# Attention values' first half as the first job, by tile and slab, under a new order table

## The chip, the cores and the metric

The kernel runs on all eight cores of one Trainium2 chip. Every core runs the same program on its own input: core c gets the rows of x up to its own 128, shifted to the end, with zero rows ahead of them, and it computes the 128 output rows of its last tile. The metric is the device time in microseconds of the slowest core.

## The reference

One hybrid block on x (1024 rows, 1024 columns). `h = RMSNorm(x) * norm_w`, and one combined projection `h @ W_in` gives q, k, v, z of attention (KA, VA, qA, zA), q, k, v, z, a, b of the delta rule (KB, VB, qB, zB, ab) and the gates.

```
ya = diff_attention(qa, ka, va, ...) * silu(za)
ob = gated_deltanet(conv(qb), conv(kb), conv(vb), ab, bb)     # causal conv of 4 taps, silu
yb = rms_norm(ob) * silu(zb)
merged = sigmoid(gate_a) * (ya @ w_up_da) + sigmoid(gate_b) * (yb @ w_up_gdn)
x = x + merged @ w_out
```

Keys and values of both branches are needed for all eight tiles of 128 rows; queries, gates and z only for the core's own tile. The delta rule goes from tile to tile through a state, so its tiles follow one another.

## The kernel before, in words

The products of the projection are made in three matmuls each: weights and h are both split into a high part (rounded to fp32r) and a low part (the rest), and high x high, high x low and low x high are added in PSUM. A **slab** is 128 rows by 512 columns of a weight (256 KB). SyncE loads slabs in order into a ring of five raw buffers. ScalarE rounds each to its high part (`split_hi`, L855), and GpSimd (the first eight, L752) or VectorE (the others, L2005) subtracts to get the low part. A slab may be loaded into a raw buffer only when the low part of the slab five before is made.

The work on TensorE is a list of **jobs** in the order `ORDER` (L88): KB0, ab, VB0, kprep0, KB1, VB1, kprep1, KA0, zB, kT0, ... , KA1, kT3, VA0, qB, ..., VA1, ..., upA. The digit behind a projection's name is the half of the tokens, 0 for tiles 0 to 3. A projection of one half (`channels`, `tokens`) has 8 slabs x 4 x 3 = 96 matmuls of 128x512; it is written slab by slab. `fill` yields after each matmul, and one yield is a **fill unit**. A job has a start in units (`plan`, L227): KB0 0 to 96, ab 96 to 128, KA0 424 to 520, KA1 550 to 646, VA0 648 to 744, qB 744 to 776, VA1 to 906.

Between the fill matmuls lie the steps of the delta rule and the transposes. The table `AT` (L99) holds for each engine and kind of step a list of places, in tenths of a unit. On TensorE the fill runs up to place // 10 and then the step is issued. On the other engines a place only orders the steps (`in_order`): each engine works its events in the order of their places, with waits on semaphores. So a step that is late holds up all that stands behind it on its engine.

**The opening.** SyncE issues x tiles 0 to 3 (512 KB each), five slabs, then tiles 4 to 7 with slabs between them, then ten small loads, then further slabs. For each tile the squares are summed on VectorE (0 and 4, L1765) or ScalarE (L873), VectorE makes the mean (L1777), GpSimd the power (`row_pow`, L762), and VectorE or ScalarE scale the rows (L1790, L1788, L888). TensorE transposes all 32 blocks of tiles 0 to 3 into eight banks (L1258), with filler matmuls on the identity between them (`keep_streaming`, L1531). ScalarE rounds each bank of four tiles into `h_hi`, times norm_w (`round_h`, L880), and VectorE makes `h_lo` (`rest_of_h`, L1796). The first job, KB0, has its first three slabs in an order of its own (`first_slabs`, L1302 and L1307), as h comes in by k. The second half of h is transposed inside KB0 at the places "PE x".

**V of the first half.** VA0 is the seventh of the eight projections that are split so. `v_tok` lies in the memory of `kv`'s first half, so the copy of its banks ("ACT v", L1168) waits until the fourth `solve` is done. PV reads `v_tok` near the end (L1468).

**Late weights.** SyncE loads the gates' and later weights as pairs of slabs (`load_late_pair`, L686), the first of them once VA0 is done. `N_EARLY` slabs use a ring of five split buffers, the others one of three.

Of the kernel before, what the change touches and what calls it, by code (L numbers as in the profile page):

```python
# [17 lines left out]
F32 = mybir.dt.float32  # L18
# [6 lines left out]
P = 128  # L25
# [4 lines left out]
HALF = 512  # L30
# [15 lines left out]
POOL_SPLITS = 8  # L46
FIRST_SLABS = 3
# [27 lines left out]
class Job:  # L75
# [3 lines left out]
    def __init__(self, kind, arg, start, units, slabs, banks):  # L79
# [9 lines left out]
ORDER = ["KB0", "ab", "VB0", "kprep0", "KB1", "VB1", "kprep1", "KA0", "zB", "kT0", "kT1", "kT2", "KA1", "kT3", "VA0", "qB", "kT7", "kT5",  # L89
         "kT4", "kT6", "qA", "qprep", "VA1", "kT8", "zA", "gate2", "yB", "pT0", "gate3", "pT1", "PV0", "upB", "PV1",  # L90
# [9 lines left out]
    "POOL lo": [613, 649],  # L100
    "POOL ab": [754],
    "POOL clear": [1321],
    "POOL kp": [2354, 4358, 8816],
    "POOL Vd": [3893, 4507, 5405, 7422],
    "POOL carry": [4141, 4441, 5123, 6085, 6790, 7123],
    "POOL s": [5138, 5358, 5443, 6012, 6717, 7063, 7253, 7375, 8205],
    "POOL late_lo": [8641, 8761, 9240, 9260, 9298, 9404, 9646, 9672, 9729, 9901, 9954, 10009, 10153, 10223, 10243, 10295, 10493, 10545,
        10808, 10896, 11102, 11251, 11307, 11373, 11541, 11620, 11688, 11767],
    "POOL own_lo": [9075],
    "POOL o_pow": [9174],  # L110
    "POOL yb_lo": [9838],
    "POOL a_pow": [10472, 10631, 10995, 11207],
# [4 lines left out]
    "ACT ab_w": [739],  # L117
    "ACT channels": [878, 914, 998, 1106, 2158, 2194, 2247, 2287, 3164, 3213, 3239, 3261, 4125, 4144, 4194, 4235],
    "ACT tap0": [949, 1033, 1141, 1189, 2229, 2268, 2454, 2724, 3275, 3648, 3682, 3708, 4168, 4214, 4315, 4474, 7748, 7770, 7866, 7899],
    "ACT tanh": [1083, 1310, 1683, 1893, 2431, 2579, 2884, 3005, 3839, 3920, 4033, 4138, 4601, 4631, 4948, 4992, 7777, 7958, 7959, 7976],  # L120
    "ACT ab": [1167, 1288],
    "ACT ab_tok": [1319],
    "ACT ab_exp": [1401],
    "ACT k_sq": [1551, 1941, 1986, 2009, 3987, 4068, 4102, 4183],
    "ACT cum": [1629],
    "ACT decays": [1916],
    "ACT kp_rows": [2320, 4294],
    "ACT kp": [2342, 4355, 8107],
    "ACT decay": [2346, 2656, 2814, 3039, 4434, 4607, 4873, 5511],
    "ACT quads": [2703, 2906, 2992, 3128, 4569, 4709, 5564, 5706],  # L130
    "ACT k_tail": [2729, 3602, 4149, 4768, 5137, 5470, 7094],
    "ACT v_in": [3324, 4082, 4340, 4902, 5350, 5741, 7648, 8502],
    "ACT Yc": [3825, 3885, 3993, 4259, 4431, 4802, 5365, 5435, 5452, 7125, 7398, 7637],
    "ACT Xd": [3871, 4464, 5440, 7510],
    "ACT Vc": [3977, 4012, 4654, 4842, 5443, 5651, 7484, 7773],
    "ACT v_new": [4047, 4356, 4971, 5227, 6257, 6867, 7908, 9000],
    "ACT s": [5118, 5134, 5178, 5371, 6378, 6408, 6452, 6489, 8084],
    "ACT s_sq": [5125, 5294, 5376, 5395, 6430, 6484, 6631, 6923, 8133],
    "ACT z": [5446, 9396],
    "ACT kT": [5478, 5500, 5539, 6522, 7787, 7841, 7952, 8043, 9186],  # L140
    "ACT v": [7358, 7386, 7418, 7448, 8978, 9044, 9139, 9162],
    "ACT own_decay": [7380],
    "ACT qB": [7733, 7755, 7757, 7779],
    "ACT q_sq": [8020],
    "ACT late_hi": [8611, 8634, 8731, 9021, 9209, 9233, 9250, 9257, 9275, 9290, 9369, 9505, 9643, 9645, 9648, 9656, 9681, 9807, 9829,
        9863, 9885, 9908, 9971, 10100, 10122, 10194, 10217, 10222, 10224, 10227, 10229, 10249, 10271, 10302, 10348, 10583, 10767, 10800,
        10866, 10888, 11071, 11148, 11187, 11211, 11236, 11260, 11307, 11488, 11511, 11566, 11589, 11612, 11635, 11658, 11682, 11705],
    "ACT own_hi": [9069],
    "ACT o_squares": [9084],
    "ACT exps": [9315, 9455, 9708, 9757, 9995, 10145, 10464, 10533],  # L150
    "ACT gate": [9640, 9949, 10668, 11048],
    "ACT yB": [9832],
    "ACT pT": [9837, 10067, 10421, 10823],
    "ACT PV": [10294, 10394, 10748, 11128],
    "ACT upB": [10326, 10371],
    "ACT o_sq": [10403, 10513, 10911, 11172],
    "ACT yA": [10759, 10925, 11139],
    "ACT yA_last": [11378],
    "ACT mT_hi": [11475, 11534, 11554, 11728],
# [2128 lines left out]
```

## Time and profile before

| | |
|---|---|
| runs | 379.26, 379.78, 408.6 us; median 379.78 us |
| the profiled execution | 379.14 us; span of its slowest core 377.3 us |
| spans of the eight cores | 373.4 to 377.3 us |
| busy, share of the span | TensorE 96%, VectorE 72%, ScalarE 61%, GpSimd 28% |
| HBM | 49.61 MB read, 133 GB/s over the span |
| instructions | 7455 |

The profiled execution is one run; its span is measured from the first to the last instruction of its slowest core, here core 1. Busy shares are means over stages with different limits. The rows further down are of core 1 where no other is named.

### The profile page before, as it was taken

How to read it: one execution, taken by the hardware profiler on the slowest of the kernel's cores; microseconds unless marked ns; L12 is line 12 of the kernel's file. 1: busy time of each engine (PE TensorE's matmuls, PEld its weight loads, DVE VectorE, ACT ScalarE, POOL GpSimd, SP SyncE). 2: the span in 40 equal slices, each digit the busy share in tenths (PEclk: the TensorE clock that was granted, in tenths of full speed). 3: DMA queues.
4: the chain of work that ended last, by engine and by line, in shares of the span. 5: the costliest groups of instructions: out<-in, count | busy, mean ns of one | idle time of the engine just before them, and what ended most of it. 6: DMA issues, size and time to landing. Idle time of an engine off the chain costs nothing.

```text
span 377.3 us, 7455 instructions; the slowest of 8 cores (373.4 to 377.3 us)
## 1 busy us (share of the span) xinstructions
PE 364.0 (96%) x2718; PEld 289.7 (77%) x2718; DVE 273.3 (72%) x691; ACT 231.5 (61%) x527; POOL 105.4 (28%) x91
## 2 busy tenths in 40 slices
PE   5799999999999999999999999999999998999986
PEld 5688668777787778888788888789888665778655
DVE  3585989569999797899867953615745279888785
ACT  2775763756856595766695262248832687996550
POOL 3463000030000215103320302530024355664652
PEclk9899999999999999999999999999999999999999
DMA  7973243522425033324715433338685388676881
GB/s 216 270 210 118 59 83 85 143 62 75 122 76 129 13 70 78 63 76 100 210 30 112 86 79 70 78 50 231 194 216 177 87 251 245 200 221 228 266 230 56
DMA packets 27307, 50.62 MB, mean 134 GB/s; under 512 B 3760, under 2 KB 4232, under 8 KB 27272
## 3 DMA queue, kind: packets, MB, share of 16 engines
q1 hardware_dynamic: 26056, 48.04, 47.6%
q10 hardware_dynamic: 1216, 2.12, 2.4%
q8 instruction: 21, 0.34, 0.4%
q14 instruction: 14, 0.11, 0.2%
HBM read 49.61 MB, written 0.54 MB: 133 GB/s over the span
## 4 chain that ended last, share of the span: by engine, by line
PE 80%; DVE 10%; DMA 4%; ACT 2%; issue 2%; POOL 0%; SPq 0%; DVEq 0%; ACTq 0%
PE PS L1360 8%; PE PS L1364 8%; PE PS L1362 8%; PE PS L1340 5%; PE PS L1344 5%; PE PS L1342 5%; PE PS L1419 4%; PE PS L1409 3%; DMA kv<-in_x 2%; PE PS L1396 2%; PE PS L1384 2%; DMA w_late<-in_w_in 2%; PE PS L1258 2%; PE PS L1621 2%; PE PS L1468 2%
## 5 line engine op out<-in xcount | busy, mean ns | idle before, releaser
L855 ACT ACTIVATE w_hi<-w_raw 128x512 fp32r<-128x512 f32 x61 | 38.0, 628 | 24.4 <-PE PS L1364 19.9
L2005 DVE TENSOR_TENSOR w_lo<-w_raw,w_hi 128x512 fp32r<-128x512 f32 x56 | 38.2, 690 | 15.0 <-ACT w_hi L855 14.9
L758 POOL TENSOR_TENSOR w_late_lo<-w_late,w_late_hi 128x512 fp32r<-128x512 f32 x28 | 39.1, 1407 | 31.7 <-ACT w_late_hi L863 31.6
L1364 PE MATMUL PS<-w_hi,h_lo 128*128 128x512 f32 x112 | 44.6, 398 | 0.0
L1360 PE MATMUL PS<-w_hi,h_hi 128*128 128x512 f32 x112 | 44.6, 398 | 0.0
L1362 PE MATMUL PS<-w_lo,h_hi 128*128 128x512 f32 x112 | 44.3, 395 | 0.0
L832 POOL TENSOR_TENSOR s_r<-s_ss,neg_half 128x8 f32<-128x8 f32 x9 | 17.0, 1884 | 76.1 <-DVE s_ss L1951 76.0
L1868 DVE SCALAR_TENSOR_TENSOR kv<-pre,half_conv,kv 128x512 f32<-128x512 f32 x48 | 35.3, 748 | 2.1 <-ACT kv L959 1.6
L863 ACT ACTIVATE w_late_hi<-w_late 128x512 fp32r<-128x512 f32 x56 | 32.2, 624 | 7.2 <-DMA w_late<-in_w_in 4.4
L2011 DVE TENSOR_TENSOR w_late_lo<-w_late,w_late_hi 128x512 fp32r<-128x512 f32 x28 | 27.2, 996 | 7.6 <-ACT w_late_hi L863 7.6
L1340 PE MATMUL PS<-h_hi,w_hi 128*128 128x512 f32 x68 | 27.4, 403 | 0.4 <-DVE w_lo L2005 0.4
L1344 PE MATMUL PS<-h_hi,w_lo 128*128 128x512 f32 x68 | 27.5, 405 | 0.0
L1342 PE MATMUL PS<-h_lo,w_hi 128*128 128x512 f32 x68 | 27.1, 398 | 0.0
L1360 PEld LDWEIGHTS PS<-w_hi,h_hi 128*128 128x128 f32 x112 | 21.1, 188 | 4.8 <-issue 0.8
L1364 PEld LDWEIGHTS PS<-w_hi,h_lo 128*128 128x128 f32 x112 | 21.1, 188 | 4.1
L1362 PEld LDWEIGHTS PS<-w_lo,h_hi 128*128 128x128 f32 x112 | 21.1, 188 | 4.1
L784 POOL TENSOR_TENSOR V<-VX,quad_of 128x1024 f32<-128x1024 f32 x4 | 8.3, 2086 | 42.2 <-DVE VX L2202 42.2
L1340 PE MATMUL PS<-h_hi,w_early 128*128 128x512 f32 x48 | 19.3, 403 | 0.0
L1342 PE MATMUL PS<-h_lo,w_early 128*128 128x512 f32 x48 | 19.3, 402 | 0.0
L1344 PE MATMUL PS<-h_hi,w_early 128*128 128x512 f32 x48 | 19.0, 395 | 0.0
L1796 DVE SCALAR_TENSOR_TENSOR h_lo<-PS,vec,h_hi 128x512 fp32r<-128x512 f32 x16 | 11.5, 747 | 6.2 <-ACT h_hi L880 6.1
L790 POOL TENSOR_TENSOR Sg<-S,egl 128x512 f32<-128x512 f32 x6 | 7.2, 1202 | 30.4 <-DVE S L2214 20.7
(324 smaller groups left out, 924.5 us busy)
## 6 DMA issues: line engine op xcount, KB each, us to landing
w_raw<-in_w_in SPq DMA_DIRECT2D x92, 256.0 KB, 3.7
w_late<-in_w_in SPq DMA_DIRECT2D x18, 512.0 KB, 5.8
kv<-in_x SPq DMA_DIRECT2D x8, 512.0 KB, 8.6
w_late<-in_w_out SPq DMA_DIRECT2D x8, 512.0 KB, 6.2
grow<-g_dram ACTq DMA_DIRECT2D x8, 256.0 KB, 3.7
w_late<-in_w_up_gdn SPq DMA_DIRECT2D x4, 512.0 KB, 8.2
w_late<-in_w_up_da SPq DMA_DIRECT2D x4, 512.0 KB, 5.4
key_mask<-in_mask SPq DMA_DIRECT2D x1, 512.0 KB, 5.2
```

Source lines behind the costliest of these rows:

```text
L758: pool.tensor_tensor(late_lo(s), place, late_hi(m).bitcast(F32), ALU.subtract).then_inc(late_lo_ready.sem, 1)
L855: act.activation(hi, place, ACT.Copy).then_inc(w_hi_ready.sem, 1)
L863: act.activation(late_hi(m), place, ACT.Copy).then_inc(late_hi_ready.sem, 1)
L1340: pe.matmul(bank, hi[:, cols], h_hi[:, k, toks], start=k == 0, stop=False)
L1342: pe.matmul(bank, hi[:, cols], h_lo[:, k, toks], start=False, stop=False)
L1344: mm = pe.matmul(bank, lo[:, cols], h_hi[:, k, toks], start=False, stop=k == NK - 1)
L1360: pe.matmul(bank, h_hi[:, k, toks], hi, start=k == 0, stop=False)
L1362: pe.matmul(bank, h_hi[:, k, toks], lo, start=False, stop=False)
L1364: mm = pe.matmul(bank, h_lo[:, k, toks], hi, start=False, stop=k == NK - 1)
L1868: dve.scalar_tensor_tensor(out=dst, in0=window(tap), scalar=half_conv[:, channel, tap:tap + 1], in1=dst, op0=ALU.mult, op1=ALU.add).then_i ...
L2005: dve.tensor_tensor(lo, slab_place(s)[0], hi.bitcast(F32), ALU.subtract).then_inc(w_lo_ready.sem, 1)
L2011: dve.tensor_tensor(late_lo(s), slab_place(s)[0], late_hi(m).bitcast(F32), ALU.subtract).then_inc(late_lo_dve_ready.sem, 1)
```

## The change

`ORDER` begins with VA0, and the other projections follow as before, each one job later, up to KA1. VA0's place between kT3 and qB is gone, so qB starts at unit 744 as before. The transposes kT4 to kT7 stand around qA in another order.

```
-ORDER = ["KB0", "ab", "VB0", "kprep0", "KB1", "VB1", "kprep1", "KA0", "zB", "kT0", "kT1", "kT2", "KA1", "kT3", "VA0", "qB", "kT7", "kT5",
-         "kT4", "kT6", "qA", "qprep", "VA1", "kT8", "zA", "gate2", "yB", "pT0", "gate3", "pT1", "PV0", "upB", "PV1",
+ORDER = ["VA0", "KB0", "ab", "VB0", "kprep0", "KB1", "VB1", "kprep1", "KA0", "zB", "kT0", "kT1", "kT2", "KA1", "kT3", "qB", "kT4", "qA",
+         "kT5", "kT6", "kT7", "qprep", "VA1", "kT8", "zA", "gate2", "yB", "pT0", "gate3", "pT1", "PV0", "upB", "PV1",
```

VA0's matmuls come in groups of pairs (tile, slab). `high` is h_hi x high slab, `token_rest` h_lo x high slab, `slab_rest` h_hi x low slab.

```
+FIRST_GROUPS = [[(0, 0), (0, 1)], [(1, 0), (1, 1)], [(0, 2), (1, 2)], [(0, 3), (1, 3)], [(0, 4), (1, 4)], [(2, 0), (2, 1), (2, 2), (2, 3)],
+                [(2, 4)], [(3, 0), (3, 1), (3, 2), (3, 3)], [(3, 4)]] + [[(t, 5) for t in range(4)]] + [[(t, 6), (t, 7)] for t in range(4)]
...
+                for i, group in enumerate(FIRST_GROUPS):
+                    if i == 5:
+                        turn_tile(2, 0)
+                        turn_tile(2, 1)
+                    if i == 6:
+                        turn_tile(3, 0)
+                    for pair in group:
+                        high(*pair)
                         yield
+                    if i < 2:
+                        turn_tile(1, i)
+                    if i == 7:
+                        turn_tile(3, 1)
+                    waiting += group if 5 <= i < 9 else []
+                    for pair in waiting:
+                        slab_rest(*pair)
+                        yield
+                    for pair in group:
+                        token_rest(*pair)
+                        yield
+                    waiting = group if i < 4 else []
+                    for pair in group if i == 4 or i >= 9 else []:
+                        slab_rest(*pair)
+                        yield
```

Half a tile (four blocks of 128 columns) is scaled, transposed, rounded and subtracted as one piece. norm_w is multiplied in by the scaling: eight transposes of broadcast columns lay it out as a row in PSUM (`norm_row`).

```
+            def turn_tile(t, m):
+                pe.wait_ge(x_scaled.sem, x_scaled.at(2 * t + m))
...
+                for j in range(4):
+                    mm = pe.transpose(turned(t, m)[:, j, :], x_in[:, t, (4 * m + j) * P:(4 * m + j + 1) * P], ident[:, :])
+                mm.then_inc(xT_ready.sem, 1)
...
+            def scale_half(t, m):
...
+                dve.scalar_tensor_tensor(out=x_in[:, t, cols], in0=x_in[:, t, cols], scalar=row_r[:, t:t + 1], in1=norm_row[:, cols],
+                                         op0=ALU.mult, op1=ALU.mult).then_inc(x_scaled.sem, 1)
```

SyncE's order of loads, and V's way out of the banks and back:

```
-            for t in range(4):
+            for t, slabs in enumerate([(), (0, 1, 2, 3), (4,), (5, 6, 7), (), (8,), (), ()]):
                 load_x(t)
-            for s in range(RAW_RING):
-                load_slab(s)
...
+                for s in slabs:
+                    load_slab(s)
...
+            sp.wait_ge(v_stored.sem, v_stored.at(3))
+            sp.wait_ge(vnew_mm.sem, vnew_mm.at(3))
+            sp.dma_start(v_tok[:, 0:4, :], v_dram.ap().rearrange("t p n -> p t n")).then_inc(v_back.sem, 16)
...
+            def take_v(t):
+                act.wait_ge(bank_done.sem, bank_done.at(JOBS["VA0"].banks[t]))
+                act.activation(v_first[:, t, :], PS[:, bank_of(JOBS["VA0"].banks[t]), :], ACT.Copy).then_inc(bank_free.sem, 1)
+                act.wait_ge(bank_free.sem, bank_free.at(JOBS["VA0"].banks[t]))
+                act.dma_start(v_dram.ap()[t], v_first[:, t, :]).then_inc(v_stored.sem, 16)
```

`v_first` is four of the five buffers of `U`; the first `triangle` waits for the stores. PV0 waits for `v_back`. On the other engines the opening is written out anew:

On GpSimd:

```
+            row_pow(0)
+            row_pow(1)
             for s in range(4):
                 split_lo(s)
-            row_pow(4)
+            row_pow(2)
             split_lo(4)
+            row_pow(3)
+            for t in range(4, NT):
+                row_pow(t)
```

On ScalarE:

```
+            square_rows(1)
+            split_hi(0)
+            round_tile(0, 0)
+            split_hi(1)
+            round_tile(1, 0)
+            split_hi(2)
+            round_tile(0, 1)
+            round_tile(1, 1)
+            split_hi(3)
+            square_rows(2)
+            split_hi(4)
+            round_tile(2, 0)
+            round_tile(2, 1)
+            round_tile(3, 0)
+            round_tile(3, 1)
+            for s in range(5, NK):
+                split_hi(s)
...
+            split_hi(10)
+            take_v(0)
             for t in range(1, 4):
...
+                take_v(t)
+            split_hi(11)
```

GpSimd makes the low parts of the first five slabs instead of the first eight; VectorE makes those of slabs 5 to 13 inside the opening. The whole table `AT` is replaced. Some of its places, before and after, in tenths of a fill unit:

```
-    "PE solve": [4040, 4190, 4880, 5220, 6250, 6860, 7900, 8900],
-    "PE update": [4090, 4420, 5030, 5310, 6490, 6930, 7960, 9080],
-    "PE scores": [9250, 9650, 9840, 10230],
+    "PE solve": [4980, 5171, 5860, 6220, 7270, 7680, 8510, 8970],
+    "PE update": [5040, 5560, 5940, 6320, 7460, 7790, 8580, 9080],
+    "PE scores": [9260, 9620, 9800, 10070],
```

## Rows read from the trace of the kernel before

**Rows 1.** The page: busy time, share of the span, instructions, by engine.

```profile
PE 364.0 (96%) x2718; PEld 289.7 (77%) x2718; DVE 273.3 (72%) x691; ACT 231.5 (61%) x527; POOL 105.4 (28%) x91
```

**Rows 2.** Waits of TensorE: us in total, times, longest.

```profile
PE PS L1258 <- DVE kv L1788: 2.6, 1, 2.6
```

**Rows 3.** The list of cores: span, mean granted clock.

```profile
core 1: 377.3 us, clock 0.994
...
core 4: 377.0 us, clock 0.995
...
core 5: 373.7 us, clock 1.000
```

**Rows 4.** Stretches: length, busy us by engine, granted clock, DMA share, GB/s.

```profile
10.00:12.00 2.00, 0.78 (x8) 0.59 (x5) 0.33 (x2) 1.41 (x3) 0.10 (x1) 1.00 1.01 198
...
14.00:16.00 2.00, 2.00 (x14) 2.00 (x13) 0.88 (x2) 1.55 (x4) 1.27 (x1) 0.65 1.04 414
...
16.00:18.00 2.00, 2.00 (x9) 1.80 (x9) 1.74 (x4) 2.00 (x5) 1.28 (x1) 0.50 0.83 270
```

**Rows 5.** The timeline, opening: start, us, engine, line, operation, tiles.

```profile
4.94 1.23 DVE L1765 CUSTOM_DVE_ANT_0 sq_junk<-kv 128x1024 f32<-128x1024 f32 x1 [0.64 <-DMA kv<-in_x]
...
6.51 0.55 POOL L762 TENSOR_TENSOR row_r<-row_ms,neg_half 128x1 f32<-128x1 f32 x1 [3.32 <-DVE row_ms L1777]
...
6.66 1.06 ACT L873 ACTIVATE sq_junk<-kv 128x1024 f32<-128x1024 f32 x1 [3.76 <-DMA kv<-in_x]
...
10.49 1.06 ACT L873 ACTIVATE sq_junk<-kv 128x1024 f32<-128x1024 f32 x1 [2.69 <-DMA kv<-in_x]
...
16.93 0.77 PE L1302 MATMUL PS<-h_hi,w_hi 128*128 128x512 f32 x1
...
25.69 0.40 PE L1340 MATMUL PS<-h_hi,w_early 128*128 128x512 f32 x1
...
25.93 0.39 PE L1342 MATMUL PS<-h_lo,w_early 128*128 128x512 f32 x1
```

**Rows 6.** L1302 and L1384, duration ns, first, last start (two of core 5).

```profile
L1302 PEld LDWEIGHTS PS<-h_hi,w_hi x12: 186/188/188, 15.2 to 21.6; 128*128 128x128 f32 x12
...
L1384 PEld LDWEIGHTS PS<-h_hi,ab_w x16: 94/94/94, 41.2 to 48.2; 128*16 128x16 f32 x16
...
L1384 PEld LDWEIGHTS PS<-h_hi,ab_w x16: 94/94/94, 43.3 to 50.2; 128*16 128x16 f32 x16
```

**Rows 7.** Groups by line: busy us, mean ns (L1788 in 10:20).

```profile
L1788 DVE TENSOR_SCALAR kv<-kv,row_r 128x512 f32<-128x512 f32 x2 | 1.0, 486 | 0.2
...
L1796 DVE SCALAR_TENSOR_TENSOR h_lo<-PS,vec,h_hi 128x512 fp32r<-128x512 f32 x16 | 11.5, 747 | 6.2 <-ACT h_hi L880 6.1
...
L855 ACT ACTIVATE w_hi<-w_raw 128x512 fp32r<-128x512 f32 x61 | 38.0, 628 | 24.4 <-PE PS L1364 19.9
...
L752 POOL TENSOR_TENSOR w_lo<-w_raw,w_hi 128x512 fp32r<-128x512 f32 x6 | 7.9, 1312 | 8.2 <-ACT w_hi L855 7.2 <-DVE w_hi L1812 1.0
...
L2005 DVE TENSOR_TENSOR w_lo<-w_raw,w_hi 128x512 fp32r<-128x512 f32 x56 | 38.2, 690 | 15.0 <-ACT w_hi L855 14.9
...
L1868 DVE SCALAR_TENSOR_TENSOR kv<-pre,half_conv,kv 128x512 f32<-128x512 f32 x48 | 35.3, 748 | 2.1 <-ACT kv L959 1.6
```

**Rows 8.** ScalarE's DMA issue (ns), late loads' issue, first late rounding.

```profile
L1128 ACTq DMA_DIRECT2D g_dram<-VX x1: 322/322/322, 61.0 to 61.0; - x1
...
274.40 1.74 SPq L686 DMA_DIRECT2D w_late<-in_w_in  x3
...
285.74 1.15 ACT L863 ACTIVATE w_late_hi<-w_late 128x512 fp32r<-128x512 f32 x2 [1.47 <-DMA w_late<-in_w_in]
```

**Rows 9.** Longer stretches, columns as in rows 4.

```profile
140.00:180.00 40.00, 40.00 (x376) 33.16 (x369) 34.74 (x114) 26.82 (x68) 10.67 (x6) 1.00 0.37 84
...
41.00:247.00 206.00, 204.61 (x1827) 163.39 (x1826) 164.41 (x485) 125.32 (x306) 36.48 (x23) 1.00 0.36 86
...
20.00:370.00 350.00, 346.46 (x2628) 274.11 (x2627) 261.51 (x669) 220.32 (x508) 96.50 (x71) 1.00 0.49 130
```

More of the change, by code:

```diff
@@ L249, in rows_of, with channels @@
         return [(what, k, col) for k in range(n)]
-    def channels(name, first, half):
+    def channels(name, half):
         col = {"K": COL_KB, "V": COL_VB}[name]
-        add(f"{name}B{half}", "channels", (name, half, first), 96, 4, rows_of("in", col), split=True)
+        add(f"{name}B{half}", "channels", (name, half), 96, 4, rows_of("in", col), split=True)
     def tokens(name, half):
@@ L707, in _ @@
             sp.dma_start(gain_rows[:, 1, :], gdn_norm_w.broadcast_to([P, P])).then_inc(gain_loaded.sem, 16)
-            for s in range(NT, FIRST_LATE - 4):
+            for s in range(9, FIRST_LATE - 4):
                 if s == JOBS["KA1"].slabs[0]:
@@ L1293, in late_slab @@
                 return late_hi(m), late_lo(s)
-            def first_slabs(job, toks):
-                def high(c, k):
-                    pe.wait_ge(w_hi_ready.sem, w_hi_ready.at(SLABS[job.slabs[k]].split))
-                    pe.wait_ge(h_lo_ready.sem, h_lo_ready.at(max(c, k)))
-                    hi, bank = split_place(SLABS[job.slabs[k]].split)[0], bank_for(job.banks[c])
-                    for part in (h_hi, h_lo):
-                        pe.matmul(bank, hi[:, c * P:(c + 1) * P], part[:, k, toks], start=k == 0 and part is h_hi, stop=False)
-                        yield
-                def low(c, k):
-                    lo = split_slab(job.slabs[k])[1]
-                    mm = pe.matmul(PS[:, bank_of(job.banks[c]), :], lo[:, c * P:(c + 1) * P], h_hi[:, k, toks], start=False, stop=False)
-                    if c == HEADS - 1:
-                        mm.then_inc(w_used.sem, 1)
-                    yield
-                for step in range(HEADS):
-                    for k in range(min(step, FIRST_SLABS)):
-                        yield from high(step, k)
-                    if step < FIRST_SLABS:
-                        for c in range(step + 1):
-                            yield from high(c, step)
-                    for k in range(min(step, FIRST_SLABS)):
-                        for c in range(HEADS):
-                            if max(c, k + 1) == step:
-                                yield from low(c, k)
@@ L1374, in fill @@
                         yield from channels(job)
+                    elif name == ORDER[0]:
+                        yield from first_tokens(job)
                     elif job.kind == "tokens":
@@ L1827, in _ @@
             scale_rows(7)
-            for n in range(NK, 2 * NK):
-                rest_of_h(n)
+            split_lo(10)
+            split_lo(11)
+            for k in range(4):
+                rest_of_h(k)
+            split_lo(12)
+            rest_of_h(4)
+            rest_of_h(5)
+            split_lo(13)
+            rest_of_h(6)
+            rest_of_h(7)
             dve.wait_ge(lam_loaded.sem, 16)
```

489 lines of the change are left out of this document (244 added, 245 removed), and 46 rows, old and new, of the table AT.

## The prediction

> **What bounds the kernel now.** I read the page first: TensorE is busy for 364.0 us of the 377.3 us span [rows 1]. The waits of TensorE come next: the longest behind the very first transfer is 2.6 us, for a scaled tile of x, in the opening [rows 2]. From 20 to 370 us TensorE is busy 346.46 of 350 us, so 3.5 us of gaps are spread over the rest [rows 9]. So the end is set by when the stream of matmuls begins, how much is in it, and how often another engine makes it wait. The change rewrites all three: a new opening, some work moved, a new table.
>
> The list of cores is read third, because the metric is the slowest of eight. Cores 1 and 4 need 377.3 and 377.0 us, core 5 needs 373.7 us [rows 3]. The two-microsecond stretches of the opening tell why for core 1: TensorE is busy only 0.78 of 2 us in 10:12 and waits on to 13.4; then the granted clock is 0.65 in 14:16 and 0.50 in 16:18, that is 1.2 GHz instead of 2.4 [rows 4]. Core 5's mean clock is 1.000 [rows 3]. The first weight matmul (L1302) is at 16.93 us on core 1 [rows 5] and at 15.2 us on core 5, and the first matmul of job ab, behind all of KB0, loads its weights at 43.3 against 41.2 us [rows 6]. These 2.1 us are most of what parts the two cores. Ahead of that matmul the order is: x tile 2 landed (10.49 us), squares, power, scaling, transposes, rounding [rows 5]. It is a chain of transfers and small steps per tile, not of matmuls.
>
> **The change, part by part.** The stream itself: both orders hold the same 96 matmuls of 128x512 for each full job; nothing is dropped. The rate is 0.235 us each (starts 25.69 and 25.93 in [rows 5]), so a full job is 96 x 0.235 = 22.5 us.
>
> The opening before: 32 transposes of four tiles, then KB0, with the 32 transposes of the second half mixed in. On core 5 KB0 goes from 15.2 to 41.2, which is 26.0 us: 22.5 for the matmuls and 3.5 for the 32 transposes, 0.44 us per four. The opening after: VA0 starts on two tiles of x. I walk it with the durations of core 1.
> - x tile 0 lands, its squares start at 4.94 us, its power starts at 6.51 and takes 0.55, as now: 7.1 [rows 5].
> - Scaling half a tile is now a two-tensor instruction with the gains in PSUM. The trace has no such one; bounds are 0.49 us (the one-tensor scaling L1788 of 128x512) and 0.75 us (L1796, two tensors, one in PSUM) [rows 7]. I take 0.75, the same form. Half 0 is ready at 7.85. The gains row in PSUM costs eight transposes, some 1.1 us, laid between 4.5 and 6.4 us where TensorE waits anyway; without that cover 1.1 us.
> - Four transposes take 0.5, rounding on ScalarE some 0.65 (as L855 [rows 7]): 9.0. But ScalarE must also square tile 1 (6.66 to 7.8 [rows 5]) and round slab 0 (0.63). That slab now travels third, right behind tile 1; tile 2 in that place took until 10.49, but is twice as long and other transfers shared its time. I put slab 0 at 8.3 us (bounds 7.2 and 10.5). ScalarE then gives slab 0 at 8.9, h at 9.6.
> - First weight matmul: 9.7 us (bounds 9.2 and 11.5), 5.5 to 7.2 us earlier than now.
> - From there ScalarE, with a step of about 0.65 us for each slab and each half tile, is the pace until about 13 us, GpSimd (1.3 us per low part, L752 [rows 7]) stands behind it, and VectorE scales and subtracts halves. Ten pairs of tile and slab, 30 matmuls, are worth 7.1 us; with tile 1's transposes (0.9) they could end at 17.7 and end at about 18.3. The first matmuls of tiles 2 and 3 wait another 0.3 to 0.6 us each for the rounding behind their transposes. I call it 1.5 us of stalls together.
> - Tile 2 is squared behind slab 3 and its power stands behind four low parts on GpSimd: ready at 16.4, its second half scaled at 17.9, just before TensorE asks at 18.3. Tile 3 follows at 21, asked for at 22.3. The low parts of slabs 5 to 7 (VectorE, after slab 0's slot is free at 26.3) are ready at 27 to 29, asked for at 28 and later. These slacks are 0.4 to 2 us.
> - The sum: 9.7 + 22.5 + 24 transposes (2.6) + 1.5 = 36.3 us for the end of VA0. To compare with ab's place now, the 32 transposes of the second half, which fall later, are added: 36.3 + 3.5 = 39.8. Against 41.2 on core 5 that is **1.4 us earlier**, against 43.3 on core 1 **3.5 us**, if the clock stays.
>
> So of the 5.5 us earlier start about 4 are given back: 24 transposes stand after the start that were before it, and 1.5 us are stalls.
>
> What is moved with it. The four copies of VA0 (0.6 us each, as L855) come at 34 to 38 us, each with a store to DRAM issued on ScalarE's queue. Such an issue took 0.32 us (L1128 [rows 8]). Behind them stand the rounding of slab 11 and of the second half of h. Slab 11 is wanted three slabs into KB0, near 44 us, so I cost them nothing; without that cover they would be 4 x 0.92 = 3.7 us. The last copy frees the bank of KB0's fourth column, wanted 2.1 us after VA0 ends; it is free at about the same moment. Cost between 0 and 1 us, taken as 0.
>
> The return of V is a 1 MB transfer that SyncE issues ahead of the late weights, at 274.4 us now [rows 8]. It first waits for the fourth solve, which is 120 fill units before, so the wait is empty. The late pairs behind it land some 4 us later (1 MB at the 198 to 414 GB/s of [rows 4] is 2.5 to 5 us). ScalarE waits for the first of them at 285.74 now, 1.47 us, and they are used from 297 us (zA's second half) on. Cost 0; without that cover 4 us. The wait of PV0 for it is 40 us behind. The late loads' new gate (KA0's end instead of VA0's) is earlier and never last.
>
> The table: every step of the delta rule moves by about 96 units (one job) up to the fifth tile, and the last two solves by 61 and 7 units (7900 to 8510, 8900 to 8970). So the room under VA0, the last long job before qB, goes. From 41 to 247 us (qB's start) it is busy 164.41 of 206 us, 80% [rows 9]. After, the same work less eight low parts (5.5 us) has 206 - 22.5 = 183.5 us: 159/183.5 = 87%. On the whole it fits, and I cost it at 0, with bounds from -3.5 (all gaps of TensorE in 20:370 gone) to +9.5 (rival B).
>
> **The sum against the profiled execution.** Span 377.3 and time 379.14: 1.8 us lie around it. All cores gain 1.4 us and core 1 more. Then core 4, which shows no loss in its opening, is slowest: 377.0 - 1.4 = 375.6, and the time 375.6 + 1.8 = 377.4. The median of the runs shown is 379.78, its two near ones 379.26 and 379.78, so I add 0.2: **377.6 us**.
>
> **Rivals.**
> A. *TensorE at half clock in the new opening.* By the walk it has about 0.8 us of work in 6:8 and 1.3 in each of the next two stretches, transposes and fillers. Core 1 lost the clock after the 0.78 us of 10:12 and the wait behind it [rows 4]. For it: 6:8 is as thin. Against: no idle piece is longer than 1 us. The loss is at most what core 1 lost to core 5 at ab, 2.1 us [rows 6]; the slack of 0.4 us ahead of tile 2 takes some of it, so 1.7. One core of eight is enough: 377.6 + 1.7 = 379.3.
> The Trainium skill, "TensorE: Matmul & The Clock Gate", Part 1, says that the throttled clock is the default state and that activity releases it. By that rule this opening would be the one that pays, and the sum would be 379.3 and not 377.6. The trace agrees so far: on core 1 the clock fell after TensorE's idle stretch.
> B. *Slower: VectorE falls behind in fill units 520 to 640.* The new table puts 58.8 us of VectorE's work there (17 low parts, 12 taps, 7 silus, 3 differences, ...), where the old one has 49.3 us in the same stretch one job earlier (12, 10, 4, 2). That is 9.5 us more, at the durations of this trace (0.69 for a low part, 0.75 for a tap [rows 7]). That stretch is about 140:180 now, where VectorE is busy 34.74 of 40 us [rows 9]. The room is 5.3 us, so 4.2 us would be left over as waits of TensorE for U, for solves and for low parts. It decides if the listed places are needed times and not only an order: 377.6 + 4.2 = 381.8; if the room can't be used, 387.1. Against: an engine that has fallen behind can catch up after unit 640, and low parts placed early can be late without harm.
> C. *The start isn't earlier in effect:* slabs 0 to 3 or tiles 2 and 3 land 2 us later than I put them, as the channels of one transfer wait for each other; then VA0 ends at 38 and the time is 379.3.
> D. *The table also closes gaps:* 377.6 - 3.5 = 374.1.
>
> **Numbers.** Forecast 0.42, A 0.20, B 0.17, C 0.09, D 0.12. The range holds the forecast, A, C, most of B and of D: **374.3 to 383.0**. Two per cent, which is about what a measurement of this kernel can tell from no change, are 7.6 us. Faster than 372.2 needs D and 2 us more: 0.05. Slower than 387.4 needs B without any room: 0.08. Within: 0.87.
>
> **What would show it.** The first weight matmul at 9.2 to 10.5 us on most cores; VA0's last near 36, ab's first at about 62.3 (39.8 + 22.5). If it is over 64, C or A is right, and the granted clock in 8:16 tells which. TensorE's waits after 20 us in sum as now; more, with VectorE as the releaser between 145 and 200 us, is B. Empty waits for the return of V. I am wrong altogether if a core has the same gap ahead of its first matmuls, or if TensorE waits for bank copies at 36 to 39 us.

## The result, and where the time went

The changed kernel takes **377.53 us** (median of 22 runs, 376.04 to 427.76) against 379.77 us for the kernel before (22 runs beside it). The ratio is 0.994, with a 95% interval of 0.9919 to 0.9961. So it is 0.4 to 0.8% faster, which is small but more than the uncertainty of the measurement. The forecast was 377.6 us. The single terms behind it fit less well than the total, as will be seen. Four of the 22 runs (398.55 to 427.76 us) were disturbed, with a lower granted clock on four or more cores; the median of the 18 others is 376.87 us, and the medians over runs below are of such others alone.

The list of cores of the changed kernel's profiled run (380.15 us) comes first, as in [rows 3].

```profile
core 0: 371.8 us, clock 1.000
core 1: 373.9 us, clock 1.000
core 2: 373.9 us, clock 0.998
core 3: 371.6 us, clock 0.999
core 4: 373.7 us, clock 0.999
core 5: 370.4 us, clock 1.000
core 6: 370.3 us, clock 1.000
core 7: 378.3 us, clock 0.995
```

Three levels can be seen: 370.3 to 371.8, 373.7 to 373.9, and one core at 378.3 that sets the time of this run. In each of the pairs 0/1, 2/3, 4/5 and 6/7 one core is quick and the other is not. This holds in nearly all other runs too, for both kernels, and which one is quick changes from run to run. So medians over the runs were taken, from the span of every core:

| kernel | runs | quicker core of a pair | slower core of a pair | slowest of eight |
|---|---|---|---|---|
| before, on the chip of c0, e1, e3 and e4 | 30 | 374.1 | 376.5 | 377.1 |
| before, on the chip of e5, e7, e8 and e9 | 29 | 374.0 | 376.2 | 377.8 |
| changed | 18 | 371.3 | 373.9 | 374.3 |
| changed, again (c0) | 8 | 371.5 | 373.9 | 375.1 |
| e1, slabs first | 12 | 371.5 | 374.0 | 374.9 |
| e3, early old table | 12 | 371.9 | 374.4 | 375.6 |
| e4, no fillers | 10 | 372.4 | 375.1 | 376.3 |
| e5, no stores | 10 | 371.6 | 373.9 | 374.9 |
| e7, rows ahead | 12 | 371.4 | 373.4 | 374.8 |
| e8, slabs first and rows ahead | 6 | 371.6 | 373.1 | 374.1 |
| e9, kernel before with rows ahead | 9 | 373.9 | 376.2 | 377.3 |

The quicker and the slower core of a pair both won about 2.6 us (c0 against before, on one chip). The middle columns resolve about half a microsecond where the time, a maximum over eight, doesn't; most of what follows rests on them and on the traces. Between chips they differ too: 376.5 and 376.2 for one and the same kernel.

**The quiet core.** Core 5 went from 373.7 [rows 3] to 370.4 us. The opening of the changed kernel on core 5, from the timeline of TensorE (start, us, engine, line, operation, tiles, count, and idle time before it):

```profile
9.30 0.66 PE L1273 MATMUL PS<-ident,kv 128*128 128x128 f32 x4
9.87 0.93 PE L1327 MATMUL PS<-w_hi,h_hi 128*128 128x512 f32 x2
10.63 0.60 PE L1273 MATMUL PS<-ident,kv 128*128 128x128 f32 x4
10.99 0.71 PE L1333 MATMUL PS<-w_hi,h_lo 128*128 128x512 f32 x2
11.92 0.73 PE L1327 MATMUL PS<-w_hi,h_hi 128*128 128x512 f32 x2 [0.22 <-ACT h_hi L880]
...
18.46 1.03 PE L1273 MATMUL PS<-ident,kv 128*128 128x128 f32 x8
```

The first weight matmul is at 9.87 us (forecast 9.7), tile 2's transposes at 18.46 (18.3). VA0's last slab is next, by its line (duration ns min, median, max; first and last start):

```profile
L1340 PE MATMUL PS<-w_lo,h_hi x24: 388/389/477, 12.8 to 35.9; 128*128 128x512 f32 x24
```

The last starts at 35.9 and ends at 36.3 us, the forecast's 36.3. Job ab loads its first weights at 61.96 us (L1430); less VA0's 22.5 that is 39.5, against 41.2 in [rows 6]. So the opening brings 1.7 us of core 5's 3.3. More of it came between 60 and 120 us. The stretches of the kernel before there, core 5, and then of the changed one (length, TensorE's busy us, granted clock, DMA share, GB/s):

```profile
60.00:80.00 20.00, 19.73 (x93) 1.00 0.66 127
80.00:100.00 20.00, 19.31 (x99) 1.00 0.30 80
100.00:120.00 20.00, 19.89 (x214) 1.00 0.39 105
```

```profile
60.00:80.00 20.00, 20.00 (x96) 1.00 0.15 40
80.00:100.00 20.00, 20.00 (x100) 1.00 0.46 127
100.00:120.00 20.00, 20.00 (x101) 1.00 0.38 103
120.00:140.00 20.00, 19.83 (x243) 1.00 0.33 81
```

Of idle time, 1.1 us became 0.2 (0.17, in the fourth stretch, where the kernel before had 0.02), a gain of 0.9 us. The jobs are the same, one job later. That the new table's order closed these gaps is tested by e3 below.

**The slow core.** On core 7 TensorE's waits are, after 9 us (us in all, times, longest):

```profile
PE PS L1384 <- ACT U L888: 3.6, 1, 3.6
PE PS L1384 <- ACT pre L962: 0.7, 1, 0.7
```

The first is the gap that the forecast named as the sign of being wrong: TensorE stands until ScalarE has copied VA0's first bank. Its timeline tells why the copy is late (core 7, ScalarE):

```profile
31.79 0.18 ACT L876 ACTIVATION_READ_ACCUMULATOR sq_junk<-kv 128x1 f32 x1
37.99 0.63 ACT L860 ACTIVATE w_early<-w_raw 128x512 fp32r<-128x512 f32 x1 [6.01 <-DMA w_raw<-in_w_in]
38.52 1.04 ACT L876 ACTIVATE sq_junk<-kv 128x1024 f32<-128x1024 f32 x1
...
39.56 0.61 ACT L860 ACTIVATE w_hi<-w_raw 128x512 fp32r<-128x512 f32 x1
40.08 0.58 ACT L888 ACTIVATE U<-PS 128x512 f32<-128x512 f32 x1
```

L860 at 37.99 rounds slab 9 and waited 6.01 us for it. The squares of tile 7, slab 10 and the copy stand behind it in the queue. SyncE's timeline on the same core has the first part of the cause:

```profile
21.59 0.41 SPq L707 DMA_DIRECT2D ab_raw<-in_w_in  x1
22.05 5.12 SPq L708 DMA_DIRECT2D lam_rows<-in_da_lambda  x1
...
29.11 13.33 SPq L680 DMA_DIRECT2D w_raw<-in_w_in  x7
```

The load of lambda keeps SyncE for 5.12 us, and slab 9 is issued at 29.11. The second part is the way from there to its landing, for slab 9 of core 7:

```profile
DMA to landing us min/median/max: 8.9/8.9/8.9
```

On core 5 the slab is issued at 25.33 and needs 4.9 us. So of the 7.8 us between the two landings 3.8 are the later issue and 4.0 the slower transfer; against core 4 (issued at 28.40, landed 6.3 us later) core 7 loses 0.7 us by the issue and 2.6 by the transfer. On cores 0, 3, 5 and 6 ScalarE finds the slab in place, and the copies start at 32.9 to 33.6 us; on cores 1, 2, 4 and 7 it waits 2.9, 2.0, 3.0 and 6.0 us. The list of waits shows TensorE's price on three of them, 0.5 (core 1), 0.6 (core 4) and 3.6 us (core 7). But it shows only the first bank. The stretch from the first weight matmul to ab's first weights is a fuller measure: 52.1 us on cores 0, 3, 5 and 6, and 53.7, 52.8, 53.8 and 57.5 us on cores 1, 2, 4 and 7. So the late slab costs TensorE 1.6, 0.7, 1.7 and 5.4 us, the last with the fall of the clock that came behind it (stretches, columns as above):

```profile
30.00:37.00 7.00, 7.00 (x32) 1.00 0.63 130
37.00:41.00 4.00, 0.37 (x2) 1.00 0.58 154
41.00:46.00 5.00, 5.00 (x17) 0.66 0.84 255
```

After the hole the granted clock is 0.66 over 41:46, so it was at the lower of its two levels (1.2 GHz) for most of it. ab's first weights load at 68.29 us there, 6.3 us behind core 5.

### The profile page after: what moved, and what is told of

Its sections match the earlier page's. It is cut to its first block, busy times and chain, and to the rows that moved or that the text cites. A ratio compares the mean times of both kernels' runs of the same rounds, so it can differ in the third digit from the quotient of the medians.

```text
span 378.3 us, 7443 instructions; the slowest of 8 cores (370.3 to 378.3 us)
## 1 busy us (share of the span) xinstructions
PE 365.1 (97%) x2716; PEld 288.6 (76%) x2716; DVE 279.7 (74%) x697; ACT 228.8 (60%) x523; POOL 101.2 (27%) x88
## 4 chain that ended last, share of the span: by engine, by line
PE 84%; DMA 7%; ACT 4%; DVE 2%; issue 2%; POOL 1%; SPq 0%; ACTq 0%; DVEq 0%
PE PS L1384 7%; PE PS L1386 6%; PE PS L1388 6%; PE PS L1465 6%; PE PS L1404 6%; PE PS L1406 6%; PE PS L1408 6%; DMA w_raw<-in_w_in 4%; PE PS L1455 3%; DMA grow<-g_dram 3%; PE PS L1757 2%; PE PS L1667 2%; PE PS L1430 2%; PE PS L1442 2%; PE PS L1516 2%; PE PS L1471 2%
## 5 line engine op out<-in xcount | busy, mean ns | idle before, releaser
L860 ACT ACTIVATE w_hi<-w_raw 128x512 fp32r<-128x512 f32 x58 | 35.6, 631 | 28.8 <-PE PS L1408 12.8
L1404 PE MATMUL PS<-w_hi,h_hi 128*128 128x512 f32 x88 | 35.7, 405 | 0.0
L1408 PE MATMUL PS<-w_hi,h_lo 128*128 128x512 f32 x88 | 35.0, 397 | 0.0
L1406 PE MATMUL PS<-w_lo,h_hi 128*128 128x512 f32 x88 | 34.8, 396 | 0.0
L1384 PE MATMUL PS<-h_hi,w_hi 128*128 128x512 f32 x72 | 28.4, 394 | 0.7 <-ACT pre L962 0.7
L1384 PE MATMUL PS<-h_hi,w_early 128*128 128x512 f32 x56 | 24.0, 428 | 3.8 <-ACT U L888 3.6
L1388 PE MATMUL PS<-h_hi,w_early 128*128 128x512 f32 x56 | 23.1, 412 | 0.0
L1386 PE MATMUL PS<-h_lo,w_early 128*128 128x512 f32 x56 | 22.8, 408 | 0.0
L860 ACT ACTIVATE w_early<-w_raw 128x512 fp32r<-128x512 f32 x22 | 13.6, 627 | 13.7 <-DMA w_raw<-in_w_in 6.0
L1408 PEld LDWEIGHTS PS<-w_hi,h_lo 128*128 128x128 f32 x88 | 16.5, 188 | 3.2
L1404 PEld LDWEIGHTS PS<-w_hi,h_hi 128*128 128x128 f32 x88 | 16.6, 189 | 3.0
L1406 PEld LDWEIGHTS PS<-w_lo,h_hi 128*128 128x128 f32 x88 | 16.6, 188 | 3.0
L1384 PEld LDWEIGHTS PS<-h_hi,w_early 128*128 128x128 f32 x56 | 10.9, 195 | 8.2 <-issue 5.1
```

The costliest lines, as they stand in the source:

```text
L860: act.activation(hi, place, ACT.Copy).then_inc(w_hi_ready.sem, 1)
L1384: pe.matmul(bank, hi[:, cols], h_hi[:, k, toks], start=k == 0, stop=False)
L1386: pe.matmul(bank, hi[:, cols], h_lo[:, k, toks], start=False, stop=False)
L1388: mm = pe.matmul(bank, lo[:, cols], h_hi[:, k, toks], start=False, stop=k == NK - 1)
L1404: pe.matmul(bank, h_hi[:, k, toks], hi, start=k == 0, stop=False)
L1406: pe.matmul(bank, h_hi[:, k, toks], lo, start=False, stop=False)
```

## The experiments

Two theories stood at the start. **L**: the late slab 9 is what the slower cores lose. **M**: ScalarE has too much work in the opening in any case. Line numbers of e1 and later kernels are a few higher than those of the changed kernel.

**c0, the changed kernel again.**

> The changed kernel again, unaltered, as the measure for the others on this chip. Both theories expect 376.0 to 377.8 us and a ratio to the kernel before of 0.992 to 0.996. In its profile ab's first weight load should be at 61.8 to 64.6 us on most cores; where a core's ScalarE waits for slab 9 beyond 36 us it should be up to 68.

377.27 us (10 runs), ratio 0.9934 (0.9909 to 0.9959). Slab 9 was waited for on cores 1, 3, 4 and 6 (1.8 to 2.5 us), and the list of waits has no wait for a bank. The timeline of core 1 has them all the same, each too short for that list (the first matmuls of KB0's second and third column on TensorE, and the copy of the third bank on ScalarE):

```profile
38.58 0.50 PE L1384 MATMUL PS<-h_hi,w_early 128*128 128x512 f32 x1
...
39.58 0.50 PE L1384 MATMUL PS<-h_hi,w_early 128*128 128x512 f32 x1
```

```profile
38.93 0.60 ACT L888 ACTIVATE U<-PS 128x512 f32<-128x512 f32 x1 [0.40 <-ACT U L888]
```

Three matmuls are worth 0.70 us, but the columns follow each other by 1.00 us, which is the pace of the four copies: between two of them ScalarE waits for the end of the first and issues its store (0.40 us of idle time). From the first weight matmul to ab it is 53.3, 52.9, 52.6 and 52.7 us on the four late cores and 52.1 on the others. So the rule is a loss of 0.5 to 1.2 us on the slower cores, and core 7's 5.4 us above are a tail. The first weight matmul is also 0.6 to 1.5 us later on these cores than on their neighbours (10.7 to 11.1 against 9.6 to 10.2 us).

**e1, slabs first.**

```
+            for s in range(9, 13):
+                load_slab(s)
             sp.wait_ge(consts_ready.sem, 8)
...
-            for s in range(9, FIRST_LATE - 4):
+            for s in range(13, FIRST_LATE - 4):
```

> Slabs 9 to 12 are loaded ahead of the ten small loads of constants, not behind them. Theory L (the late load of slab 9 holds ScalarE's queue, and behind it the copies of the first job's banks, on four cores of eight): slab 9 is in place before 32 us on every core, the first copy of a bank starts at 33 to 34.5 us everywhere or as soon as its bank is done, TensorE's wait for a bank (3.6 us on core 7) is gone, ab's first weight load comes at 61.8 to 62.8 us on all eight cores (in the changed kernel 61.8 to 68.3), and the slowest core's span falls from 374 to 378 to 371.5 to 373; time 374.0 to 375.5 us. Rival M (ScalarE has too much work in the opening, whenever the slab comes): the copies still start at 36 us or later on cores 1, 2, 4 and 7, and the time stays at 376.5 to 378 us. Rival S (the small constants, now later, are waited for): a wait for them appears on VectorE and the time is 377 us or more.

376.94 us, ratio 0.9936: nothing was won. Yet L's steps all came: no wait for slab 9, copies from 33.2 to 34.2 us, ab's weights at 62.0 to 63.1 us on all eight cores, 52.1 us behind the first weight matmul on all but one (52.6). L is right about the opening and wrong about the sum; M fell, and S too, as VectorE waits for no constant on any core. The gain is given back between 105 and 125 us on cores 0, 2, 4, 6 and 7. TensorE's waits on core 6, 62 to 160 us:

```profile
PE PS L1386 <- ACT pre L964: 1.8, 2, 1.1
PE PS L1386 <- DVE w_early L1851: 0.9, 1, 0.9
```

Core 1 has 0.2 us there. Up to 105 us the timelines of both run alike, 0.47 us apart. Then VectorE on core 6 waits (list of waits, 95 to 130 us), where core 1 has no such line:

```profile
DVE gam L2161 <- DMA grow<-g_dram: 3.0, 2, 1.6
```

`grow` are the decay rows of a tile, 256 KB read back from HBM. There is one place for them, so the load for the next tile is issued only when the last one is used (line `load_grow(t + 1)` in `decay`). From issue to landing, core 1 and then core 6, 80 to 130 us:

```profile
DMA to landing us min/median/max: 3.2/3.5/3.8
```

```profile
DMA to landing us min/median/max: 4.0/5.2/6.6
```

This is theory **G**: where the rows come late, VectorE's chain slips, ScalarE takes KB1's banks late, and TensorE waits at the start of the next job. The changed kernel's own chain of waits on core 7 has the same (start, us):

```profile
112.10 4.58 DMA grow<-g_dram
118.71 5.27 DMA grow<-g_dram
```

**e3, early old table.** The places up to 4160 (fill unit 416) are those of the old table plus 960 (96 units), as in

```
-    "ACT tap0": [1920, 1970, 2000, 2330, 3249, ...
+    "ACT tap0": [1909, 1993, 2101, 2149, 3189, ...
```

> The changed kernel, but for events up to unit 4160 of the new table the places of the table before, moved on by 960 units (the transposes of x and of the vectors keep their new places). Theory T (the new table closed gaps in which TensorE waited between 60 and 120 us: 1.3 us of idle time on core 5 before, 0.2 after): the idle time of 0.8 to 1.3 us comes back between 80 and 140 us on most cores, and the time is 0.8 to 1.5 us over that of the changed kernel on the same chip. Rival O (the 1.6 us that core 5 won behind the opening come from elsewhere, as from V's first half being gone from the late middle): the time is within 0.3 us of the changed kernel's and no such gap shows.

377.95 us, ratio 0.9947. In 62:160 TensorE is busy 97.28 to 97.30 of 98 us on every core, where the quiet cores of c0 have 97.84. So 0.55 us come back, half of what T expected, and the pair medians rise by 0.4 and 0.5 us. But no core has the 0.7 to 1.4 us of bank waits (for ScalarE's L962) that cores 3, 4 and 6 of c0 have. The new table spends the slack that covered the decay rows: it gains 0.55 us early and exposes the slower core of a pair to a late transfer. How these two add up over many runs the profiles alone don't say: in c0's, the slower cores have 96.47 to 97.84 us of work in this stretch, no more on the whole than e3's, and still their median over the runs is 0.5 us lower than e3's.

**e4, no fillers.** `keep_streaming` loops over `range(0)`.

> The ten matmuls that only keep TensorE streaming in the opening are left out; nothing waits for them. Theory C (they hold the clock at its upper level, so that the first tokens run at full pace): without them the granted clock is 0.5 to 0.7 in some stretch between 5 and 20 us, the first job ends 1 to 3 us later on most cores, and the time is 1 to 3 us over the changed kernel's. Rival F (the transposes alone are enough): clock 1.00 throughout, first matmul at the same 9.7 to 11.0 us, time within 0.4 us of the changed kernel's.

378.03 us, ratio 0.9967; both pair medians rise, by 0.9 and 1.2 us. TensorE on core 2, start and duration of two or four matmuls:

```profile
8.79 1.12 PE L1273 MATMUL PS<-ident,kv 128*128 128x128 f32 x4 [0.55 <-DVE kv L1830]
9.70 1.23 PE L1327 MATMUL PS<-w_hi,h_hi 128*128 128x512 f32 x2
...
11.43 1.20 PE L1333 MATMUL PS<-w_hi,h_lo 128*128 128x512 f32 x2
...
14.53 0.62 PE L1333 MATMUL PS<-w_hi,h_lo 128*128 128x512 f32 x2
```

The start is as early as ever (9.70), but two matmuls take 1.2 us until 13.5 us and 0.62 behind it; with the fillers four transposes take 0.66 and 0.60 from 9.3 us on. The granted-clock column shows 1.00 through both, so this expectation missed; the durations are double, as at the lower level. C is right in kind at the low end of its price, by the medians; the column alone would have acquitted it. By the rule of the Trainium skill, "TensorE: Matmul & The Clock Gate", Part 1 (throttled by default, released by activity), the opening without the ten small matmuls should run slow at first; the trace agrees, 1.23 against 0.93 us for the first pair and 1.20 against 0.71 for the next.

**e8, slabs first and rows ahead.** Odd tiles' rows go to `z[:, 0, :]`, free until 298 us, and are counted on another semaphore; both first loads are issued together:

```
-                if t < OWN:
+                if t + 2 < NT:
                     act.wait_ge(egl_ready.sem, egl_ready.at(t))
-                    load_grow(t + 1)
+                    load_grow(t + 2)
```

> Slabs 9 to 12 ahead of the small loads, and the decay rows (256 KB a tile, read back from HBM) in two places instead of one, so that each load is issued a tile ahead: rows of odd tiles go to the place of z's attention half, which is free until then. Theory G (what took back the gain of slabs_first is that VectorE waits for these rows between 105 and 121 us: 3.2 and 4.5 us on its cores 0 and 6, 1.0 on core 1, so ScalarE copies the banks late and TensorE waits 1.8 to 2.7 us at the start of the next job; 0.2 on core 1): no wait for rows above 0.3 us, TensorE's waits between 62 and 160 us at most 0.3 us on every core, all spans 370 to 372 us, time 373.0 to 374.5 us. Rival P (the waits for rows are only one face of cores crowding the same memory; without them another transfer is late): some core still loses 1 us or more before 160 us, and the time stays at 376 us or more.

375.97 us (6 runs), ratio 0.9914 (0.988 to 0.9949). Mechanism G holds. From 62 to 160 us TensorE has no wait at all on core 0 (1.8 us in e1), and on core 6 (2.7 us in e1) only the two below. VectorE still waited 0.9 to 1.7 us for one tile's rows on every core, where 0.3 us or less were expected; that wait held up nothing on TensorE.

```profile
PE PS L1731 <- issue: 0.4, 1, 0.4
PE PS L1393 <- ACT pre L970: 0.2, 1, 0.2
```

The slower core of a pair is at 373.1 us. e8 ran on another chip than c0 and e1; on its own chip e5 (the changed kernel but for the stores) has 373.9, so the repairs are worth 0.8 us there, and 0.5 us in e10 below. The size missed: 0.8 instead of 2 us, and time 375.97 instead of 373.0 to 374.5. What else was late is seen in its profiled run: core 0 began at 12.2 us behind a late x tile and slab 0, core 7 waits 1.0 us for `v_new` between 160 and 298 us, and core 4 lost the clock (stretches):

```profile
140.00:145.00 5.00, 4.56 (x89) 0.87 0.41 61
145.00:150.00 5.00, 5.00 (x30) 0.50 0.01 2
150.00:155.00 5.00, 5.00 (x49) 0.61 0.19 52
```

It fell after a hole of 0.44 us amid small matmuls, with "issue" as what it waited for, and that core reached the scores at 302.4 us, where the slower cores of the other pairs did at 297.6 to 298.8. What made the hole stays open. So P is right in part: with one wait gone, others stand behind it.

**e7, rows ahead alone.**

> The decay rows a tile ahead alone; slabs and small loads as in the changed kernel. Theory: cores on which slab 9 is late (1 to 3.6 us of TensorE's time around 37 to 40 us on up to two cores, under 0.6 us on two more) stay so, the others end at 370 to 372 us; time 374.5 to 376 us, between slabs_and_rows and the changed kernel. If slab 9's lateness never sets the slowest core by itself, the time equals that of slabs_and_rows.

376.80 us, ratio 0.9929. The slower of a pair is at 373.4 us, between e5 and e8 on the same chip, as expected; the time missed its range by 0.8 us. In its profile the waits for a bank are back on cores 1 and 5 (1.4 and 0.4 us), slab 9 having been 3.8 and 2.7 us late.

**e5, no stores.** The four `act.dma_start(v_dram...)` are out, and the 1 MB load reads x.

> The changed kernel without the four stores of V's first half; the load that brings it back reads the same 1 MB from x, so the part of V is wrong and all other work is there. If the stores cost nothing (forecast): ab's first weight load at the same 61.8 to 64.6 us on cores without the wait for slab 9, time within 0.5 us of the changed kernel's 377.3. If they hold ScalarE's copies or crowd the slabs behind them: the four copies follow each other in 0.6 us instead of 0.9 to 1.0, and the time is 1 us or more lower.

377.12 us, ratio 0.9946; pair medians 371.6 and 373.9. The stores cost nothing that shows in the medians. Half of the rival came all the same: without stores the four copies need 2.04 us together, a step of 0.49 us and not 1.00, and on core 1, where slab 9 is late, KB0's columns follow each other by 0.7 us. So on a core with a late slab the stores, with the waits before them, cost some 0.3 us a column (an estimate from 1.00 less 0.70), and on the others nothing. The late slab itself isn't touched by this edit, so its loss remained.

**e9, the kernel before with rows ahead.**

> The kernel before with the decay rows a tile ahead and nothing else. There VectorE waited for the rows on four cores (0.3 to 2.3 us) and TensorE's idle time from 60 to 120 us was 1.1 us on a core without such a wait. Theory: the old table left slack there, so the time falls by at most 0.5 us (ratio to the kernel before 0.998 to 1.001). Rival: the rows were already a bound before; the time falls by 1 us or more, and the change's own gain is smaller than it looks.

379.57 us, ratio 0.999 (0.9966 to 1.0014); pair medians 373.9 and 376.2, as without it. The old table had the slack; the rows became a bound only with the new one.

**e2, lambda later, and e6, lambda thrice** (one profiled run each).

```
-            sp.dma_start(lam_rows[:, :, :]...
...
             for s in range(9, FIRST_LATE - 4):
+                if s == 13:
+                    sp.dma_start(lam_rows[:, :, :]...
```

> Of the small loads only that of lambda (1 KB repeated to 128 partitions) is moved behind slab 12. Theory A (that load itself holds SyncE's queue for 1.2 to 5.1 us, as the changed kernel's trace has it on all cores): the other small loads take 0.3 to 0.5 us each, slab 9 is issued at 22 to 25 us on every core, ScalarE doesn't wait for it, and ab's first weight load comes at 61.8 to 63.5 us. Theory B (the queues are full with slabs and tiles of x at that time, and whichever load is issued near 22 us is held): the hold of 1 to 5 us moves to a neighbour (a bias or gain load, or slab 9), and slab 9 lands as late as before, at 35 to 38 us on some cores.

> The lambda load is issued three times in a row, twice to a place of no use. Theory A: each takes its part in holding the queue, slab 9 is issued 3 us later or more and the copies of the first banks start at 38 us or later on most cores; TensorE waits 2 to 4 us for them there. Theory B: two more loads of 128 KB cost 0.6 to 2 us more in all, and the pattern over the cores stays as in the changed kernel.

In e2 (376.04 us) the hold moves to the neighbour, here on core 5:

```profile
21.78 0.41 SPq L707 DMA_DIRECT2D ab_raw<-in_w_in  x1
22.23 4.41 SPq L708 DMA_DIRECT2D a_dt<-in_gdn_a_log  x1
```

A load of four numbers per partition is held 4.41 us. So B is right about the hold: it met both loads that were tried there. But A's result came too: ScalarE waited on two cores only, 1.5 us for slab 9 (core 6) and 0.7 us for slab 10 (core 5). And e6 is a strong dose: 384.22 us, with this wait on core 0 and 5.4, 4.6, 5.1, 2.4 and 1.7 us on cores 3, 4, 6, 5 and 7:

```profile
PE PS L1389 <- ACT U L893: 7.7, 1, 7.7
```

What parts these runs is seen from slab 9's issue and its way to landing, on the eight cores of each profile. The line below the table is that of e6's core 0:

| run | slab 9 issued, us | issue to landing, us | the same, cores that issue at 27.7 us or later |
|---|---|---|---|
| e2, lambda later | 24.8 to 28.1 | 3.6 to 5.4 | 3.9 to 5.4 |
| changed (and c0) | 25.0 to 29.1 | 3.7 to 8.9 | 5.5 to 8.9 |
| e6, lambda thrice | 26.3 to 29.8 | 5.4 to 12.1 | 5.4 to 12.1 |

```profile
DMA to landing us min/median/max: 12.1/12.1/12.1
```

The issue hardly moves; the landing does. So the hold of the queue puts slab 9's issue near 28 us on the slower cores in all of them, and ScalarE, which asks near 32 us, would nearly get it in time. What makes the slab late beyond that is, as far as one run each of e2 and e6 shows, the 128 KB of lambda, once or three times, in flight ahead of it.

**e10 and c10, both repairs beside the changed kernel.**

> Slabs 9 to 12 first and decay rows a tile ahead, once more, beside the changed kernel on the same chip. The two repairs take 0.6 to 3.6 us from four or more cores and nothing from the rest, so the slowest core should lie 1 to 2 us lower: 375.0 to 376.3 us. If its median is within 0.5 us of the changed kernel's, other disturbances (a late first tile of x, a fall of the granted clock in the middle) set the slowest core as often.

> The changed kernel beside it: 376.5 to 377.8 us, ratio to the kernel before 0.992 to 0.996.

376.34 against 376.43 us, six runs each. The kernel before took 394.85 to 428.23 us there, with a lowered granted clock on some cores each time, so the ratios to it (0.941) say nothing, and only the two are compared. Slower of a pair: 373.2 against 373.7 us. The repair is seen again in the middle column and not in the time; that it beats the changed kernel isn't shown. On e10's core 1 TensorE now waits 0.9 us for `v_new` between 160 and 298 us, as core 7 of e8 did.

## Why the prediction was right, and where not

- **The walk of the opening held.** 9.87 for 9.7 us, 18.46 for 18.3, 36.3 for 36.3. The scaling by two tensors, bounded 0.49 to 0.75 us and taken as 0.75, measured 0.744. Those are of core 5, a quick one; over all cores the first weight matmul was at 9.7 to 11.0 us, inside the bounds of 9.2 to 11.5 but late by up to 1.3 us on the slower cores. Bounds from rows and a walk of the engines together did this.
- **"These slacks", "slab 11 is wanted near 44": the step that failed.** The copies were costed at nothing (0 to 1 us) by asking when slab 11 is wanted. The slab ahead of them, slab 9, was not asked about, nor was SyncE's queue, where two tiles of x and eleven small loads stand between slab 8 and slab 9. Measured: 0.7 to 1.7 us on three cores and 5.4 on core 7 (with the clock), 0.5 to 1.2 on four cores in c0, 0 on the quicker cores. The forecast had the sign for it (waits for bank copies) but no price.
- **The table, cost 0: mis-sized.** It was worth 0.9 us on the quiet core between 60 and 140 us, of which e3 shows 0.55 as the table's early places. Rival D (-3.5) was right in kind, not in size. And it had a second effect that no rival named: it took the slack of the decay rows, 0.7 to 1.4 us on three cores of c0. What the rest of core 5's 3.3 us is made of isn't settled.
- **Which core sets the time.** "Core 4 is slowest, all cores gain 1.4" was wrong on both counts. Both cores of a pair gained 2.6 us by the medians. A core with a mean clock under 0.997 was in 26 of 30 runs of before and in 7 of 18 of the changed kernel, which fits the fall of [rows 4] in the opening being gone, though where it fell in those runs wasn't seen. It doesn't always fall there: core 4 of the profiled run before, which the forecast made the slowest as it shows no loss in its opening, had a granted clock of 0.69 in 185:190, in the same 5 us in which TensorE waited 0.6 us with "issue", and had lost 1.2 us more than its neighbours in 60:100. The total came out near in part by luck. The slowest span, put at 375.6, has a median of 374.3 us; 2.3 us and not 1.8 lie around it in the median run; and 377.53 is 0.7 us above the 376.87 us of the result's section. The 0.2 us that the forecast adds is no clean step either: the median stood 0.64 us above the profiled run, which would have given 378.0.
- **"If it is over 64, C or A is right."** Three cores were over 64 us (64.26, 64.63, 68.29). A is out on each: the four transposes just before the first weight matmul take 0.65 to 0.66 us, as on core 5, and not the 1.1 us of e4 (the granted clock reads 1.00 too, but e4 shows that this column doesn't settle it there). Slabs 0 to 3 were nearly on time (first weights at 10.4 to 10.9 us), so C is a part at most, 0.7 to 1.2 us over the 9.7. What was missing from the list was the banks behind slab 9: 1.7, 1.6 and 5.4 us. A sign that a third cause shares doesn't tell two apart.
- **A fell** as a forecast for this kernel, since fillers cover the thin stretches. e4 prices what they hold off: 0.9 to 1.2 us, not 1.7.
- **B fell.** VectorE is busy 19.52 of 20 us in 180:200 on core 5, and TensorE 20.00 of 20: the places were an order and not needed times, so a full engine cost nothing. The return of V cost nothing (no wait), as put, and the stores nothing that shows in e5's medians, though some 0.3 us a column where slab 9 is late.

## What to carry to other kernels

When a step is placed behind others on an in-order engine, walk what stands directly ahead of it, and that thing's transfer back through the queue that issues it, small loads included. A schedule packed tighter turns spare time into sensitivity: look for loads that are issued only when their one buffer is free, and issue them a step ahead before packing. When the metric is the slowest of several cores, compare medians of like cores; a repair worth 0.5 to 0.8 us on four of them hardly shows in the maximum. A list of waits can leave out short ones: they are seen in the pace of the matmuls, or in the distance of two fixed points.

## What was not expected of the hardware

- One core of each pair (0/1, 2/3, 4/5, 6/7) is some 2.5 us slower than the other, in both kernels: medians 374.1 and 376.5, 371.3 and 373.9. In e1 the same 256 KB loads took 3.5 us on core 1, a quick one, and 5.2 on core 6. The Trainium skill, "HBM Reference", Specifications (TRN2), says that the two cores of a pair share the bandwidth of one memory. That transfers take longer on one core of each pair agrees with it, though no run here left one core of a pair idle, and why the two don't come out alike stays open.
- The issue of one small transfer held SyncE for 1.2 to 5.1 us (lambda, on the eight cores of the changed kernel) and 4.41 us (another load in its place, e2), while most of the others around it took 0.22 to 0.46 us to issue. Slabs are not exempt: slab 9's own issue took 0.92 us on cores 3 and 5, and one slab's on core 7 2.4 us.
- A load of 128 KB (lambda, repeated to all partitions) ahead of a slab of 256 KB lengthened the slab's way from issue to landing on the cores that issue it at 27.7 us or later: 3.9 to 5.4 us without it (e2), 5.5 to 8.9 with one, 5.4 to 12.1 with three (e6).
- In e4 the granted-clock column reads 1.00 while two matmuls take 1.2 us that take 0.62 us a little later: so near the start of a program the durations are the measure and not the column.
- A hole of 3.6 us was followed by a granted clock of 0.66 in 41:46; one of 0.44 us among small matmuls (e8, core 4) stands in a stretch of 0.87, with 0.50 and 0.61 in the two stretches of 5 us behind it; both were back at 1.00 in the next. Holes of 0.5 and 0.6 us on cores 1 and 4 of the changed kernel were followed by 1.00.
